# The low parts of sixteen projection units made by VectorE, and a new order of the first S5 steps on TensorE

## What was changed

GpSimd no longer makes the low parts of units 3 to 18; VectorE makes them, at sixteen places between its steps for S5 (`split_low(3)` to `split_low(18)`). Units 1, 2 and 19 to 35 stay with GpSimd. On TensorE the last four input matrices are turned and the chunk states computed right after unit 11; units 12 and 13 follow, then the first turn, then units 14 and 15 and the kernels. One unit instead of two stands between the kernels and the second turn, and five instead of four after the Toeplitz products. The input matrices get four buffers instead of two, and complex products of VectorE are made by four instructions on both parts at once instead of six.

```diff
@@ -31,7 +31,7 @@
...
-FILL_SCAN, FILL_Y, FILL_LEVEL, GLU_AT, LATE = (2, 1), 4, (2, 1, 1, 1, 1, 1, 1, 0), 1, 3
+FILL_SCAN, FILL_Y, FILL_LEVEL, GLU_AT, LATE = (1, 1), 5, (2, 1, 1, 1, 1, 1, 1, 0), 1, 3
 N_COLS = 3 * G + 5 * CH + 2
@@ -71,6 +71,7 @@
...
 RING = 4
+DVE_LOW = (3, 19)
 TURN_AT = 10
@@ -86,7 +87,7 @@
...
-    return 6 + m % 2 if U_V + 2 <= m < U_G else m % 2
+    return m % 2
@@ -146,13 +147,14 @@
...
         small = part(60, [G * 32])
-        Wnat = [part(176 + 4 * i, [8, L, GH]) for i in range(2)]
+        Wnat = [part(kb, [8, L, GH]) for kb in (176, 180, 144, 148)]
         wsum = part(192, [8, L, GH])
...
         S = part(176, [G, NC])
-        Ec, Es = part(64, [G, NC]), part(72, [G, NC])
+        E = part(64, [2, G, NC])
+        Ec, Es = E[:, 0], E[:, 1]
         turned_sum = part(192, [G, NC])
-        etmp = part(192, [G, NC // 2])
+        etmp = part(192, [2, G, NC // 2])
         Yc = part(64, [G, NC])
@@ -264,6 +266,7 @@
...
         w_low_ready = sem("w_low_ready")
+        w_low_by_dve = sem("w_low_by_dve")
         unit_computed = sem("unit_computed")
@@ -429,7 +432,7 @@
...
                 pool.tensor_tensor(w_lo[:, m], w_in_s[:, m], w_hi[:, m], ALU.subtract).then_inc(w_low_ready, 1)
-            split = [AHEAD]
+            split = [DVE_LOW[1]]
@@ -447,13 +450,10 @@
...
                 pool.dma_start(zU[q], uT[:, q]).then_inc(zu_stored, 16)
-                split_low(AHEAD + q + 1)
             pool.wait_ge(zu_stored, 16 * CH)
...
                 pool.dma_start(Uc[GH * tau:GH * tau + GH], by_step(zU, tau)).then_inc(chunks_loaded, 16)
-            split_low(U_G)
-
             split_low(AFTER_SCAN + AHEAD)
@@ -693,15 +693,20 @@
...
         def _(pe):
+            def wait_low(m):
+
+                if m == 0 or DVE_LOW[0] <= m < DVE_LOW[1]:
+                    pe.wait_ge(w_low_by_dve, m - AHEAD + 2 if m else 1)
+                else:
+                    pe.wait_ge(w_low_ready, m if m < AHEAD else AHEAD + m - DVE_LOW[1])
+
             def unit(m):
...
                 first = m - (m - U_V) % 2 if pair else m
-                pe.wait_ge(w_low_ready, first + 2 if pair else m + 1)
-                if U_V + 2 <= m < U_G:
-                    pe.wait_ge(states_taken, 4)
-                elif m >= 2:
+                wait_low(first + 1 if pair else m)
+                if m >= 2:
                     pe.wait_ge(unit_taken, m - 1)
@@ -732,7 +737,7 @@
...
                         last = pe.transpose(PS[:, 2 + q % 2, a * P:(a + 1) * P],
-                                            Wnat[q // 2 % 2][:, 4 * (q % 2) + a].rearrange("p l h -> p (l h)"), ident)
+                                            Wnat[q // 2][:, 4 * (q % 2) + a].rearrange("p l h -> p (l h)"), ident)
                     last.then_inc(in_turned, 1)
@@ -741,7 +746,7 @@
...
             turn((2, 3))
-            for m in range(TURN_AT + 1, U_V + 2):
+            for m in range(TURN_AT + 1, U_V):
                 unit(m)
@@ -752,7 +757,7 @@
...
                     last.then_inc(chunk_states, 1)
-            for m in range(U_V + 2, U_G):
+            for m in range(U_V, U_V + 2):
                 unit(m)
@@ -774,10 +779,10 @@
...
                 pe.wait_ge(states_taken, j + 1)
-                if j == 2:
-                    pe.wait_ge(unit_taken, U_G)
                 pe.matmul(PS[:, 4 + j], JT, S[:, 8 * j:8 * j + 8].rearrange("p g c -> p (g c)"),
                           start=True, stop=True).then_inc(state_turned, 1)
+            for m in range(U_V + 2, U_G):
+                unit(m)
             kernels()
@@ -1041,19 +1046,23 @@
...
-            def cmul(outr, outi, ar, ai, br, bi, t):
-                chain(tt(t, ar, br, ALU.mult))
-                chain(tt(outr, ai, bi, ALU.mult))
-                chain(tt(outr, t, outr, ALU.subtract))
-                chain(tt(t, ar, bi, ALU.mult))
-                chain(tt(outi, ai, br, ALU.mult))
-                chain(tt(outi, t, outi, ALU.add))
-
+            def extend(z, to, frm, n, at, t):
+
+                new, old = z[:, :, :, to:to + n], z[:, :, :, frm:frm + n]
+                br, bi = (z[:, a, :, at:at + 1].unsqueeze(1).to_broadcast([P, 2, G, n]) for a in range(2))
+                tt(new, old, br, ALU.mult)
+                chain(tt(t, old, bi, ALU.mult))
+                tt(new[:, 0], new[:, 0], t[:, 1], ALU.subtract)
+                chain(tt(new[:, 1], new[:, 1], t[:, 0], ALU.add))
+
+            def split_low(m):
+                dve.wait_ge(w_high_ready, m - AHEAD + 1)
+                tt(w_lo[:, m % RING], w_in_s[:, m % RING], w_hi[:, m % RING], ALU.subtract).then_inc(w_low_by_dve, 1)
...
             dve.wait_ge(first_w_high, 1)
-            tt(w_lo[:, 0], w_in_s[:, 0], w_hi[:, 0], ALU.subtract).then_inc(w_low_ready, 1)
+            tt(w_lo[:, 0], w_in_s[:, 0], w_hi[:, 0], ALU.subtract).then_inc(w_low_by_dve, 1)
             for i in range(4):
@@ -1104,6 +1113,7 @@
...
             chain(dve.tensor_scalar(sm(6), sm(6), sgn, None, ALU.mult))
+            split_low(3)
@@ -1116,30 +1126,29 @@
...
             chain(dve.tensor_scalar(CX, CX, nsgn, None, ALU.mult))
+            split_low(4)
             for lo, n in ((1, 1), (2, 2), (4, 4)):
-                def power(a, k0, kn):
-                    return a[:, :, k0:k0 + kn]
-                t3 = Wnat[1].rearrange("p a l h -> p (a l h)")[:, 0:G * n].rearrange("p (g k) -> p g k", g=G)
-                br = prw[:, :, lo:lo + 1].to_broadcast([P, G, n])
-                bi = piw[:, :, lo:lo + 1].to_broadcast([P, G, n])
-                cmul(power(prw, lo + 1, n), power(piw, lo + 1, n), power(prw, 1, n), power(piw, 1, n), br, bi, t3)
+                t3 = Wnat[1].rearrange("p a l h -> p (a l h)")[:, 0:2 * G * n]
+                extend(pw, lo + 1, 1, n, lo, t3.rearrange("p (a g k) -> p a g k", a=2, g=G))
+                if n == 2:
+                    split_low(5)
...
             chain(last)
+            split_low(6)
             for q in range(4):
                 gs = slice(8 * q, 8 * q + 8)
-                if q >= 2:
-                    dve.wait_ge(in_turned, 2 * (q - 1))
                 full = [P, 8, L, GH]
-                tt(Wnat[q % 2], BB[:, gs, :].unsqueeze(2).to_broadcast(full),
+                tt(Wnat[q], BB[:, gs, :].unsqueeze(2).to_broadcast(full),
                    rpr[:, gs].unsqueeze(3).to_broadcast(full), ALU.mult)
...
                          rpi[:, gs].unsqueeze(3).to_broadcast(full), ALU.mult))
-                chain(tt(Wnat[q % 2], Wnat[q % 2], wsum, ALU.add))
+                chain(tt(Wnat[q], Wnat[q], wsum, ALU.add))
                 dve.engine_nop().then_inc(in_matrices, 1)
+                split_low(7 + q)
@@ -1151,6 +1160,7 @@
...
+            split_low(11)
             for q in range(4):
@@ -1159,16 +1169,18 @@
...
                 tt(Wout[:, gs], Wout[:, gs], wtmp, ALU.subtract).then_inc(out_matrices, 1)
+                if q < 2:
+                    split_low(12 + q)
+            split_low(14)
+            split_low(15)
...
                 n = 1 << lv
-                low, high = slice(0, n), slice(n, 2 * n)
-                cmul(Ec[:, :, high], Es[:, :, high], Ec[:, :, low], Es[:, :, low],
-                     Ec[:, :, n - 1:n].to_broadcast([P, G, n]), Es[:, :, n - 1:n].to_broadcast([P, G, n]),
-                     etmp[:, :, low])
+                extend(E, n, 0, n, n - 1, etmp[:, :, :, 0:n])
+            split_low(16)
@@ -1182,6 +1194,8 @@
...
                 dve.engine_nop().then_inc(scan_turned, 1)
+                if j >= 2:
+                    split_low(15 + j)
             for j in range(4):
...
                 js = PS[:, 4 + j].rearrange("p (a b) -> p a b", a=8)
```

## The program it belongs to

```python
proj = x @ w_in                      # 512 x 1024 @ 1024 x 4608
u, q, f, i, g, gate_a, gate_b = split(proj)
# S5: 32 groups, 64 complex states each, 16 channels a group
lam_bar = exp(lam * dt)
b_bar = ((lam_bar - 1) / lam)[..., None] * b_mat
_, states = associative_scan(combine, (lam_bar, u @ b_bar))
y_a = gelu(real(states @ c_mat) + d * u);  y_a = y_a * sigmoid(y_a @ w_glu + b_glu)
y_b = hgrn2(q, f, i, g)
mix = (sigmoid(gate_a) * (y_a @ w_pa) + sigmoid(gate_b) * (y_b @ w_pb)) @ w_o
x = layer_norm(alpha * x + mix)
x = layer_norm(alpha * x + peer(x))  # 8 heads, 16 experts each, gathered rows
```

## The kernel as it stood

| what | value |
|---|---|
| median time | 1735.58 us |
| profiled execution: its own time, its span | 1735.49 us, 1733.7 us |
| TensorE (PE) busy | 1510.5 us, 87% |
| VectorE (DVE) busy | 1195.1 us, 69% |
| ScalarE (ACT), GpSimd (POOL) busy | 731.2 us, 676.0 us |
| chain of waits: DMA, PE, DVE, ACT | 42%, 35%, 15%, 5% |
| low parts by GpSimd (line 439), 33 of them | 84.1 us, 2550 ns each |
| ends of units that follow each other on PE | 5.44 us apart |
| matmuls of unit 18, behind the second turn | 7.26 us |
| PE busy from 0 to 125 us, 125 to 150, 150 to 300 | 114.32, 16.21, 145.69 us |

### Profiler output for the unedited kernel

One profiled execution on the slowest core, in us unless ns is written; L12 is line 12 of the kernel. 1 busy time (PEld: TensorE's weight loads), 2 busy tenths in 40 slices (PEclk: granted clock), 3 DMA queues, 4 the chain that ended last, 5 costly groups with the idle time before them and its releaser, 6 DMA issues.

```text
span 1733.7 us, 15205 instructions
## 1 busy us (share of the span) xinstructions
PE 1510.5 (87%) x4600; PEld 752.8 (43%) x4600; DVE 1195.1 (69%) x2625; ACT 731.2 (42%) x1879; POOL 676.0 (39%) x576
## 2 busy tenths in 40 slices
PE   7997999999988888888979898888888787889776
PEld 6886877675433333333424333333333232324222
DVE  8996665535877766676666676766666676666665
ACT  4331654201345444444544444444444454444443
POOL 5611412001644344434444444444444443444440
PEclk9998999999999999999999999999999999999999
DMA  6423421363999999999999999999999999999994
GB/s 222 112 59 79 122 85 49 146 267 113 420 422 421 421 421 421 422 421 422 422 421 422 421 421 421 422 421 422 420 421 420 422 416 423 415 421 407 422 421 201
DMA packets 92643, 591.23 MB, mean 341 GB/s; under 512 B 13696, under 2 KB 13824, under 8 KB 25728
## 3 DMA queue, kind: packets, MB, share of 16 engines
q0 software_dynamic: 75088, 541.10, 75.8%
q1 hardware_dynamic: 17184, 48.05, 8.1%
q10 hardware_dynamic: 288, 1.11, 0.2%
HBM read 584.85 MB, written 4.19 MB: 340 GB/s over the span
## 4 chain that ended last, share of the span: by engine, by line
DMA 42%; PE 35%; DVE 15%; ACT 5%; issue 2%; POOL 0%; SPq 0%; DVEq 0%; POOLq 0%
DMA arena<-in_peer_uv,idxU 41%; PE PS L979 16%; DVE arena L1042 8%; PE PS L945 5%; PE PS L724 4%; DVE arena L1458 4%; PE PS L920 3%; PE PS L908 2%; PE PS L851 1%; ACT arena L666 1%; PE PS L812 1%; ACT arena L660 1%; ACT L658 1%; ACT L651 1%; PE PS L831 1%
## 5 line engine op out<-in xcount | busy, mean ns | idle before, releaser
L979 PE MATMUL PS<-arena 128*128 128x512 f32 x2016 | 975.5, 618 | 189.9 <-ACT arena L666 188.0
L1458 DVE CUSTOM_DVE_ANT_0 arena<-arena 128x1024 f32<-128x1024 f32 x512 | 626.2, 1224 | 388.2 <-DMA arena<-in_peer_uv,idxU 388.1
L474 POOL DMA_INDIRECT arena<-in_peer_uv,idxU x512 | 569.0, 1111 | 831.0 <-PE PS L979 670.7
L979 PEld LDWEIGHTS PS<-arena 128*128 128x128 f32 x2016 | 362.3, 193 | 768.6 <-ACT arena L666 441.2
L658 ACT ACTIVATE arena<-acts 128x1 f32<-128x1 f32 x512 | 103.6, 202 | 664.5 <-DVE acts L1458 663.5
L1042 DVE TENSOR_TENSOR arena<-arena 128x256 f32<-128x256 f32 (+6 forms) x232 | 204.9, 897 | 35.5 <-ACT arena L596 30.3
L666 ACT ACTIVATE arena<-sq,arena 128x128 f32<-128x128 f32 x504 | 202.3, 401 | 16.5
L660 ACT ACTIVATE arena<-arena,gates 128x1 f32<-128x1 f32 x512 | 150.8, 295 | 16.6
L439 POOL TENSOR_TENSOR w_lo<-w_in_s,w_hi 128x1024 fp32r<-128x1024 f32 x33 | 84.1, 2550 | 163.0 <-ACT w_hi L549 162.9
L945 PE MATMUL PS<-arena 128*128 128x512 f32 x256 | 119.4, 593 | 0.4 <-DMA arena<-in_w_pq 0.4
L724 PE MATMUL PS<-x_hi,w_lo 128*128 128x512 f32 x256 | 104.0, 406 | 9.4 <-DVE x_lo L1042 8.8
(11 more groups left out here) (191 smaller groups left out, 1080.2 us busy)
## 6 DMA issues: line engine op xcount, KB each, us to landing
w_in_s<-in_w_units SPq DMA_DIRECT2D x36, 512.0 KB, 3.6
arena<-in_w_pq SPq DMA_DIRECT2D x8, 1024.0 KB, 16.8
arena<-in_peer_uv,idxU POOLq DMA_INDIRECT x512, 20.0
arena<-in_w_o SPq DMA_DIRECT2D x2, 2048.0 KB, 15.0
arena<-in_xT SPq DMA_DIRECT2D x4, 512.0 KB, 6.3
arena<-in_w_pa SPq DMA_DIRECT2D x1, 2048.0 KB, 8.2
arena<-in_w_pb SPq DMA_DIRECT2D x1, 2048.0 KB, 7.6
arena<-in_x SPq DMA_DIRECT2D x4, 512.0 KB, 5.3
```

What stands on the lines that cost most here:

```text
L474: pool.indirect_dma_start(uv[b].rearrange("p a d -> p (a d)"), None, peer_uv, bass.IndirectOffsetOnAxis(idxU[n % 2][:, k:k + 1], 0)).then_ ...
L979: last = pe.matmul(PS[:, 4 + 2 * (tile % 2) + e], diag[:, m % NDIAG], uv[row_buffer(m)][:, 1, 512 * e:512 * e + 512], start=head == 0 and ...
L1458: dve.tensor_tensor_reduce(uv[b][:, 0], uv[b][:, 0], x1[:, n // HEADS], 1.0, 0.0, ALU.mult, ALU.add, acts[n % 2][:, k:k + 1]).then_inc(u_d ...
```

## Measured

The kernel now needs 0.62% more time.

| | before | after |
|---|---|---|
| median of 20 runs | 1736.07 us | 1742.47 us |
| lowest, highest | 1734.36, 1738.78 us | 1739.23, 1762.6 us |
| ratio of the runs, 95% interval | | 1.0062 (1.0046 to 1.0077) |
| profiled execution, span | 1733.7 us | 1738.0 us |
| VectorE busy, GpSimd busy | 1195.1, 676.0 us | 1166.0, 631.9 us |

The kernel became slower by 0.6%. Its runs also spread: 11 of the 20 lie at 1739.2 to 1743.0 us and 9 at 1750.4 to 1762.6 us, while the 20 of before span 4.4 us. This is why the ratio, which uses all runs, is larger than that of the medians (1.0037). TensorE's granted clock, a mean over the whole run, was 0.979 to 0.983 of 2.4 GHz in the 11 and 0.925 to 0.977 in the 9. The profiled execution took 1739.8 us, so it shows the lower group.

What follows compares the result with a forecast made beforehand. It took TensorE as the bound up to 300 us, gaining only where it idles. Waits removed and added put the Toeplitz products at 149 like for like instead of 157.2, about 8 us gained: 1727.5 us, range 1722.5 to 1733.

Steps and rivals of the forecast that it cites:

- VectorE gets faster when GpSimd's subtractions go, and the scan ends near 127 us: On VectorE up to the scan's end: sixteen blocks of about 2.2 us go, sixteen splits of 1.25 us come.
- The wait in front of the second turn goes: TensorE after unit 17: second turn ready near 132 us behind unit 16, no wait for VectorE's scan left.
- About 3.7 us of idle TensorE behind unit 11: Turns behind unit 11 need ScalarE, which first rounds unit 15 and waits for its load until 82.68: about 3.7 us.
- the sentence on how it might come out slower: Sixteen low parts each about 1 us late, two new waits lower the clock: 1741 us; slower by over 0.2%, chance 0.06.
- No wait elsewhere ahead of the Toeplitz products: TensorE ahead of the Toeplitz products: only two new waits named, behind unit 11 and for the Toeplitz transfers.
- About 3.7 us of wait for the Toeplitz transfers: Ahead of the Toeplitz products: 13 us of work covers transfers of about 16.5 us with landing; some 3.7 us of wait.
- The low parts of units 3 and 4 add 0.7 us: TensorE at units 3 and 4: their low parts come late from VectorE, adding 0.7 us.
- The forecast start of the Toeplitz products: Near 143.5 us with unit 18 (5.4 us) still to do, 149 like for like, against 157.2 before.

Runs made afterwards that it cites:

- the four experiments ahead of them: VectorE's part with old order, 1726.86 us; new order, low parts on GpSimd, 1749.83; changed kernel, ScalarE taking turned matrices first, 1740.94; taking kernels first too, 1737.99.

## Looking back

### Why the prediction was wrong

The prediction was 1727.5 us, 8 us faster; the kernel took 1742.5 us, 0.6% slower.

**Main cause.** The new order puts the last turns of input matrices and the chunk states right behind unit 11, where TensorE waits 4.0 us for ScalarE, which first rounds unit 15. Behind that wait TensorE's granted clock stood at 0.50 (1.2 GHz) until 103 us, so the chunk states took 13.4 us instead of 7.3 and unit 12 about 7.6 instead of 5.75: 8 us beside the 4 of the wait. With ScalarE's two roundings moved behind its takes, and nothing else, the clock stayed at 1.00 there and the chunk states were done 9.6 us earlier; 4 of 12 runs took 1729.6 to 1731.4 us, but the median was 1740.9, as a second wait, in front of the Toeplitz products, cost as much in the others. With every new wait gone (ScalarE's roundings behind its takes of the turned matrices and of the kernels, and two units instead of one in front of the second turn) the kernel took 1722.3 us, ratio 0.992.

Step by step, as the prediction put it:

- *VectorE gets faster when GpSimd's subtractions go, and the scan ends near 127 us.* The mechanism holds: a 128x32 product fell from 2.87 to 0.19 us and a low part costs 1.23 us. But nearly half of the gain was idled away: VectorE was ready at 87.3 us and waited 12.4 us for the chunk states, which came at 99.7, so the scan ended at 134.2 us. With every new wait gone the chunk states came at 90.4 and the scan ended at 123.7. The prediction also had no term for the shorter complex products. Of the 13.6 us by which the scan ended earlier, the rotations of the chunk states gave 10.0 (26.02 to 16.06 us): three of their products had stood beside a subtraction and took 2.3, 2.4 and 2.7 us instead of 0.2, 0.3 and 0.7, which is 6.2 us, and the other 3.8 are left for the shorter products. With only VectorE's part made, the kernel took 1726.9 us, ratio 0.9945. By the Trainium skill ("SBUF — State Buffer", section "SBUF: two separate sides") a VectorE instruction with two inputs in SBUF, the memory that both engines read here, and a GpSimd instruction that reads SBUF share a port pair under an exclusive lock: the one that starts first holds it for the whole instruction. The trace agrees: before the change a 128x64 product begun at 105.12 us, beside a subtraction from 104.93 to 107.35, took 2.32 us, to 107.44, and its like behind it 0.24.
- *The wait in front of the second turn goes.* It went: VectorE waits 9.4 us for TensorE there now.
- *About 3.7 us of idle TensorE behind unit 11.* Measured 4.0. The size was right and the price wrong. This is the step that failed: the sum took the wait as 3.7 us and nothing behind it, and 8 us stood behind it. The lower clock stood only in the sentence on how it might come out slower, though the profile of before already showed a wait followed by a clock of 0.69. That sentence's 1741 us came near the 1742.5 measured by half its reason only: it also had each low part come about 1 us late, and with only VectorE's part made TensorE waited 1.4 us for low parts in all.
- *No wait elsewhere ahead of the Toeplitz products.* A second one was missed: in front of the third group of kernels TensorE waited 3.1 us, since ScalarE first rounds unit 18, whose load starts only when units 14 and 15 are both done. It is the same pattern as with unit 15.
- *About 3.7 us of wait for the Toeplitz transfers.* The prediction's own figures, 16.5 us of transfers behind 13 us of cover, give 3.5. Measured 1.2 us: the cover was 14.6 us long, as the second turn took 3.4 us instead of the 2 that is in the 13, and the transfers had landed 15.8 us behind the kernels.
- *The low parts of units 3 and 4 add 0.7 us.* TensorE waited 0.39 and 0.24 us for them, and unit 11 was taken 1.0 us later than before.

The terms close. The forecast start of the Toeplitz products was 143.5 us and the measured one 154.1. The low clock gives 6.2 + 1.9, the kernels' wait 3.1, the second turn 1.4, the first wait 0.3, the late start 0.3, and the smaller wait for the transfers takes off 2.5: 10.7 of 10.6 us. With one more unit still to do (5.4 us) the kernel stood 2.3 us behind that of before. The levels, the stage that follows the S5 branch, began 2.55 us late, and the first of them ran at a lower clock (0.60 and 0.83 between 198 and 210 us, against 1.00 before) behind a wait of 1.9 us that both kernels have; the gathers began 4.1 us late.

*The range, 1722.5 to 1733.* It held neither the middle nor the spread. The wait in front of the Toeplitz products costs next to nothing in some runs and about 13 us in others: with both of ScalarE's roundings moved and this wait left, 3 of 8 runs lay at 1724.7 to 1728.3 us and 4 at 1740.2 to 1741.9, and with 5.4 us of work in front of it none of 6 runs was over 1726.4. In a profiled execution of the kernel with only the roundings of units 14 and 15 moved, the Toeplitz stage, eight groups of 16 products, ran at 3.4 us a group instead of 1.8. In the changed kernel this is the likely source of the 9 runs at 1750 us and more. None of those was profiled, so it is inferred: their mean clock was 0.925 to 0.977, against 0.979 to 0.983 in the other 11; with the low parts left on GpSimd a profiled execution of 1759.7 us had the clock at 0.50 in the Toeplitz products; and with only that wait taken away the kernel took 1742.2 to 1744.1 us in 5 runs. These 5 and the 6 above ran on another chip than the four experiments ahead of them, three of which have such groups; that the chip plays no part is not shown.

What decides in a given execution whether the clock falls stays open. By the Trainium skill ("TensorE: Matmul & The Clock Gate", section "What's actually happening") the monitor that sets the clock runs freely and does not start again with the kernel, so that the point at which the clock changes depends on where in its cycle the work falls. No run here shows the monitor itself, and that this is why the same wait costs in one run and not in another is not shown.

### What to carry to other kernels

Price a new wait of TensorE with what stands behind it (here 4 us of wait had 8 us behind it): read the granted clock behind the waits of the profile at hand, and if it falls there, add to the wait the time that the next stage loses at half the clock. When one engine's chain is made faster, look at what it waits for next: VectorE idled 12.4 us for the chunk states. When work is taken from between two steps of one engine's fixed order, look at every other in-order engine for the job that the removed work had covered, here a rounding that waits for a load ahead of a copy that TensorE needs. And runs that fall into groups can tell of a short wait that sometimes costs far more than its length: the groups, about 13 us apart, were gone in both kernels that had lost a wait of 1.2 us.

### What the runs showed of the hardware

- A wait of 1.1 or 1.2 us in front of 64-column products was followed by a clock of 0.50 in two of the four profiled executions that have it (in one of them from 150 to 170 us, with TensorE busy all the time), and by a clock of 1.00 in the other two. With no wait there the clock was at 1.00 through the same products.
- In the changed kernel TensorE was busy without a gap from 86 us on, with 64-column products, and the clock was at 0.50 up to 102 us, at 0.59 from there to 104 and at 1.00 from 104 us, in unit 12 with its 256-column products. With the roundings of units 14 and 15 moved behind ScalarE's takes, the clock was at 0.57 from 122 to 126 us, behind the kernels' wait of 3.0 us, and at 1.00 from 126.
- A VectorE product of 0.19 us took 2.87 us beside a GpSimd subtraction of 2.40 us. VectorE makes the same subtraction in 1.23 us.
- Three GpSimd subtractions of 2.4 us, over VectorE's 26 us of rotations, lengthened them by 6.2 us.
